# The second half of the last expert's down projection in two column quarters, each summed over all inner blocks by a K = 128 combine

**Profile.** One profiled execution on the slowest core, in us unless ns is written; L12 is line 12 of the kernel. 1 busy time (PEld: TensorE's weight loads), 2 busy tenths in 40 slices (PEclk: granted clock), 3 DMA queues, 4 the chain that ended last, 5 costly groups with the idle time before them and its releaser, 6 DMA issues.

```text
span 1390.8 us, 21692 instructions
## 1 busy us (share of the span) xinstructions
PE 1121.1 (81%) x8754; PEld 640.4 (46%) x8754; DVE 544.8 (39%) x1150; ACT 331.2 (24%) x610; POOL 33.1 (2%) x96
## 2 busy tenths in 40 slices
PE   8999999999999988676767767776767766667676
PEld 7888887878888733222222222222322222222222
DVE  5555566566665633322222322233232323222324
ACT  5554457666544210000000000000000000000002
POOL 1000000110001000000000000000000000000001
PEclk9999999999999999888898898898898998988989
DMA  7766663226785999999999999999999999999997
GB/s 225 261 211 182 176 171 122 92 91 207 269 293 173 407 424 425 426 427 424 426 428 426 427 424 426 427 427 426 427 424 426 427 427 426 427 424 428 427 424 306
DMA packets 93623, 481.20 MB, mean 346 GB/s; under 512 B 11719, under 2 KB 22093, under 8 KB 61454
## 3 DMA queue, kind: packets, MB, share of 16 engines
q1 hardware_dynamic: 93084, 478.22, 86.3%
q10 hardware_dynamic: 306, 2.11, 0.4%
q0 software_dynamic: 192, 0.31, 0.2%
HBM read 478.52 MB, written 2.10 MB: 346 GB/s over the span
## 4 chain that ended last, share of the span: by engine, by line
PE 45%; DMA 42%; ACT 4%; SPq 4%; DVE 3%; issue 2%; ACTq 0%; DVEq 0%
DMA gu<-in_w_up 40%; PE ps L580 7%; PE ps L582 7%; PE ps L581 7%; PE ps L1007 6%; PE ps L1062 5%; PE ps L981 4%; SPq L416 2%; DMA down<-in_w_down 1%; DVE w_lo L1563 1%; SPq L426 1%; PE ps L992 1%; PE ps L547 1%; ACT x_slots L1469 1%; PE ps L785 1%
## 5 line engine op out<-in xcount | busy, mean ns | idle before, releaser
L1007 PE MATMUL ps<-gu,xe 128*32 128x256 f32 x3968 | 304.2, 474 | 177.2 <-DMA gu<-in_w_up 177.2
L1007 PEld LDWEIGHTS ps<-gu,xe 128*32 128x32 f32 x3968 | 149.3, 135 | 352.0 <-DMA gu<-in_w_up 221.9
L2059 DVE TENSOR_TENSOR x_sum<-ps,x_sum 128x512 f32<-128x512 f32 x240 | 149.1, 684 | 317.5 <-PE ps L1019 317.5
L1563 DVE TENSOR_TENSOR w_lo<-w_raw,w_hi 128x1024 fp32r<-128x1024 f32 (+1 forms) x138 | 164.3, 1201 | 130.2 <-ACT w_hi L1182 127.3
L580 PE MATMUL ps<-w_hi,a_hi 128*128 128x512 f32 (+1 forms) x472 | 185.7, 393 | 0.9 <-DVE w_lo L1563 0.9
L581 PE MATMUL ps<-w_lo,a_hi 128*128 128x512 f32 (+1 forms) x472 | 182.1, 386 | 0.0
L582 PE MATMUL ps<-w_hi,a_lo 128*128 128x512 f32 (+1 forms) x464 | 179.1, 386 | 0.0
L1182 ACT ACTIVATE w_hi<-w_raw 128x1024 fp32r<-128x1024 f32 (+1 forms) x138 | 142.1, 1039 | 130.5 <-PE ps L582 112.4
L1062 PE MATMUL ps<-down,turned 128*32 128x512 f32 x976 | 119.5, 633 | 24.4 <-ACT turned L1482 24.4
L1476 ACT ACTIVATE sg<-ps 128x128 f32<-128x128 f32 x31 | 8.6, 278 | 547.6 <-PE ps L1007 547.6
L981 PE MATMUL ps<-x_res,hot 128*32 128x512 f32 x496 | 111.9, 1030 | 0.0
(11 more groups left out here) (325 smaller groups left out, 872.1 us busy)
## 6 DMA issues: line engine op xcount, KB each, us to landing
gu<-in_w_gate SPq DMA_DIRECT2D x60, 2048.0 KB, 29.8
gu<-in_w_up SPq DMA_DIRECT2D x59, 2048.0 KB, 34.3
down<-in_w_down SPq DMA_DIRECT2D x118, 1024.0 KB, 20.9
w_raw<-in_w_in SPq DMA_DIRECT2D x56, 512.0 KB, 3.9
w_raw<-in_w_out SPq DMA_DIRECT2D x32, 512.0 KB, 4.7
w_raw<-in_w_mem_kv SPq DMA_DIRECT2D x16, 512.0 KB, 3.9
down<-in_w_down SPq DMA_DIRECT2D x16, 512.0 KB, 10.9
gu<-in_w_up SPq DMA_DIRECT2D x7, 1024.0 KB, 12.1
```

The costliest lines, as they stand in the source:

```text
L1007: mm = pe.matmul(ps[5][j * SLOTS:(j + 1) * SLOTS, 0:2 * P].rearrange("s (m f) -> s m f", m=2), xe[:, k, :], gu[side][:, b, :, kk, j * P:(j ...
L1563: ve.tensor_tensor(w_lo[:, u % RING, :, 0:n], w_raw[:, u % RING, :, 0:n], w_hi[:, u % RING, :, 0:n], ALU.subtract).then_inc(S("w_split"), 1)
L2059: ins = ve.tensor_tensor(x_sum[:, t, cols], ps[g][:, :], (x_res if first else x_sum)[:, t, cols], ALU.add)
```

**Timings so far.**

| what | value |
|---|---|
| time, median of 3 | 1390.81 us (1390.64 to 1391.1) |
| the profiled execution, its own time | 1392.49 us |
| its span in the profile | 1390.8 us |
| PE busy | 1121.1 us, 81% of the span |
| DVE busy | 544.8 us, 39% |
| ACT busy | 331.2 us, 24% |
| mean granted TensorE clock | 0.927 |
| memory traffic | 481.20 MB, mean 346 GB/s |
| DMA queue q1 | 86.3% of 16 engines' span |

**Reference program.**

```python
def rms_norm(x, g):
    xf = x.astype(jnp.float32)
    y = xf * lax.rsqrt(jnp.mean(xf * xf, axis=-1, keepdims=True) + EPS)
    return (y * g.astype(jnp.float32)).astype(x.dtype)

# in hierarchical_moe: t is (256, 2048), combine (256, 32), w_down (32, 512, 2048)
a = jnp.einsum('td,edf->tef', t, w_gate)
u = jnp.einsum('td,edf->tef', t, w_up)
act = jax.nn.silu(a) * u * combine[:, :, None]
y = jnp.einsum('tef,efd->td', act, w_down)

# in reference
x = x + hierarchical_moe(rms_norm(x, norm_ffn[l]), ...)
return rms_norm(x, norm_final)
```

**Modification.** The first half (quarters 0 and 1) stays as it was, with shorter names. The second half is now loaded, projected and combined as quarters 2 and 3. For a quarter, the four inner blocks j each write their own group of 32 rows of the bank in one set of four matmuls with nothing accumulated; the combine contracts over all 128 rows and so also sums the four blocks. The loads of the half are eight of 128 x 512 instead of four of 128 x 1024. TensorE takes quarter 2 and then quarter 3, each as down, wait for the copy to `y_sb`, combine for t = 0, combine for t = 1; ScalarE makes one copy for each of the two. The square of quarter 2 of tile 1 moves from ScalarE to VectorE, ahead of the sum of tile 0.

```diff
--- before.py
+++ after.py
@@ -503,16 +503,20 @@
                     sp.dma_start(gu[1][:, b, m, q0:q1, :].rearrange("p k f -> p (k f)"),
                                  rows[:, (k0 + q0) * FE:(k0 + q1) * FE]).then_inc(
                                      S(f"last_loaded{part}"), 16)
-            for half in range(2):
-                cols = slice(half * D // 2, (half + 1) * D // 2)
-                for jj in range(2):
-                    for b, dst in enumerate((down0, down1)):
-                        if half == 0 and jj == 0:
-                            sp.wait_ge(S(f"down_used{b}"), total_1)
-                        j = 2 * b + jj
-                        sp.dma_start(dst[:, jj, cols],
-                                     w_down[0, EXPERTS - 1, j * P:(j + 1) * P, cols]).then_inc(
-                                         S(f"last_down{half}{jj}"), 16)
+            for jj in range(2):
+                for b, dst in enumerate((down0, down1)):
+                    if jj == 0:
+                        sp.wait_ge(S(f"down_used{b}"), total_1)
+                    j = 2 * b + jj
+                    sp.dma_start(dst[:, jj, 0:D // 2],
+                                 w_down[0, EXPERTS - 1, j * P:(j + 1) * P, 0:D // 2]).then_inc(
+                                     S(f"last_down{jj}"), 16)
+            for q in range(2, 4):
+                cols = slice(q * UN, (q + 1) * UN)
+                for j in range(NJ):
+                    sp.dma_start((down0, down1)[j // 2][:, j % 2, cols],
+                                 w_down[0, EXPERTS - 1, j * P:(j + 1) * P, cols]).then_inc(
+                                     S(f"last_down{q}"), 16)
             sp.wait_ge(S("gu_used1"), total_1)
             sp.dma_start(g_fin[:, D // 2:D], norm_final[D // 2:D].rearrange("(a d) -> a d", a=1).to_broadcast(
                 [P, D // 2])).then_inc(S("final_gain_loaded"), 16)
@@ -1083,25 +1087,40 @@
                                 start=(k == 0), stop=(k == KD - 1))
                     return mm
 
-                def down_half(half, bank):
+                def down_half(bank):
 
                     for jj in range(2):
-                        pe.wait_ge(S(f"last_down{half}{jj}"), 32)
+                        pe.wait_ge(S(f"last_down{jj}"), 32)
                         for q in range(2):
                             for b, w in enumerate((down0, down1)):
                                 rows = slice((2 * q + b) * SLOTS, (2 * q + b + 1) * SLOTS)
-                                j, n0 = 2 * b + jj, (2 * half + q) * UN
+                                j = 2 * b + jj
                                 mm = pe.matmul(ps[bank][rows, :], act_t[:, j * SLOTS:(j + 1) * SLOTS],
-                                               w[:, jj, n0:n0 + UN], start=(jj == 0), stop=(jj == 1))
+                                               w[:, jj, q * UN:(q + 1) * UN], start=(jj == 0),
+                                               stop=(jj == 1))
                     mm.then_inc(S("last_down_made"), 1)
 
-                def combine_half(half, t):
+                def down_quarter(q, bank):
+
+                    pe.wait_ge(S(f"last_down{q}"), 64)
+                    for j in range(NJ):
+                        mm = pe.matmul(ps[bank][j * SLOTS:(j + 1) * SLOTS, :],
+                                       act_t[:, j * SLOTS:(j + 1) * SLOTS],
+                                       (down0, down1)[j // 2][:, j % 2, q * UN:(q + 1) * UN],
+                                       start=True, stop=True)
+                    mm.then_inc(S("last_down_made"), 1)
+
+                def combine_half(t):
 
                     for q in range(2):
                         rows = slice(2 * q * SLOTS, 2 * (q + 1) * SLOTS)
-                        pe.matmul(ps[LAST_BANKS[t][2 * half + q]][:, :], turned_6[rows, t, :],
-                                  y_sb[rows, :], start=(half == 0 or t == 1), stop=True).then_inc(
-                                      S("last_combined"), 1)
+                        pe.matmul(ps[LAST_BANKS[t][q]][:, :], turned_6[rows, t, :],
+                                  y_sb[rows, :], start=True, stop=True).then_inc(S("last_combined"), 1)
+
+                def combine_quarter(t, q):
+
+                    pe.matmul(ps[LAST_BANKS[t][q]][:, :], turned_6[:, t, :], y_sb[:, :], start=(t == 1),
+                              stop=True).then_inc(S("last_combined"), 1)
 
                 def spread_gain(g):
 
@@ -1142,16 +1161,17 @@
                     S("bank6_turned"), 1)
                 residual(0, 3)
                 pe.wait_ge(S("bank6_copied"), n + 1)
-                down_half(0, 7)
+                down_half(7)
                 pe.wait_ge(S("last_y"), 1)
-                combine_half(0, 0)
-                combine_half(0, 1)
-                pe.wait_ge(S("last_added"), 1)
-                down_half(1, 0)
-                pe.wait_ge(S("last_y"), 2)
-                combine_half(1, 0)
+                combine_half(0)
+                combine_half(1)
                 pe.wait_ge(S("final_gain_copied"), 2)
-                combine_half(1, 1)
+                for q in (2, 3):
+                    pe.wait_ge(S("last_added"), q - 1)
+                    down_quarter(q, q - 2)
+                    pe.wait_ge(S("last_y"), q)
+                    combine_quarter(0, q)
+                    combine_quarter(1, q)
 
             gather_first()
             rank_all()
@@ -1513,11 +1533,11 @@
             sc.activation(turned_6[:, TT, :], ps[6][:, TT * P:(TT + 1) * P], ACT.Copy).then_inc(
                 S("bank6_copied"), 1)
 
-            def last_y(half, bank):
-
-                sc.wait_ge(S("last_down_made"), half + 1)
-                if half:
-                    sc.wait_ge(S("last_combined"), 2 * TT)
+            def last_y(made, combined, bank):
+
+                sc.wait_ge(S("last_down_made"), made)
+                if combined:
+                    sc.wait_ge(S("last_combined"), combined)
                 sc.activation(y_sb[:, :], ps[bank][:, :], ACT.Copy).then_inc(S("last_y"), 1)
 
             def last_square(count, t, g, src):
@@ -1527,16 +1547,14 @@
                 sc.activation(squares[:, :], src, ACT.Square, accum_out=chunk_ss[:, t, g:g + 1]
                               ).then_inc(S("final_squared"), 1)
 
-            last_y(0, 7)
+            last_y(1, 0, 7)
             for i, (t, g) in enumerate(((0, 0), (0, 1), (1, 0))):
                 sc.wait_ge(S("last_added"), i + 1)
                 last_square(i, t, g, x_sum[:, t, g * UN:(g + 1) * UN])
-            last_y(1, 0)
-            for g in (2, 3):
-                sc.wait_ge(S("last_combined"), 3 + g)
-                last_square(1 + g, 0, g, ps[LAST_BANKS[0][g]][:, :])
-            sc.wait_ge(S("last_added"), 5)
-            last_square(5, 1, 2, x_sum[:, 1, 2 * UN:3 * UN])
+            for q in (2, 3):
+                last_y(q, 2 * q, q - 2)
+                sc.wait_ge(S("last_combined"), 2 * q + 1)
+                last_square(1 + q, 0, q, ps[LAST_BANKS[0][q]][:, :])
             for i, (t, g) in enumerate(((0, 0), (0, 1), (1, 0))):
                 sc.wait_ge(S("final_rstd"), t + 1)
                 sc.wait_ge(S("gain_applied"), i + 1)
@@ -2160,12 +2178,14 @@
 
             ve.wait_ge(S("last_added"), 4)
             last_square(0, 1)
-            last_add(7, 1, 2)
-            last_sum(0, 5, 1)
+            last_add(6, 1, 2)
+            ve.wait_ge(S("last_added"), 5)
+            last_square(1, 2)
+            last_sum(0, 5, 2)
             last_add(8, 1, 3)
             ve.wait_ge(S("last_added"), 6)
-            last_square(1, 3)
-            last_sum(1, 6, 2)
+            last_square(2, 3)
+            last_sum(1, 5, 3)
             ve.wait_ge(S("final_gain_loaded"), 16)
             for t, g in ((0, 2), (0, 3), (1, 1), (1, 2), (1, 3)):
                 ve.wait_ge(S("final_rstd"), t + 1)
```

**Predicted.** The prediction took the kernel's end as a chain from the last down weights (1377.33 us) through down, copy and combine; a second round puts the last add 2.7 us later, so 1390.8 + 2.8 = 1393.6 us, range 1392.3 to 1394.7.

**Effect.** About level: a run takes 0.22% more time than it did.

| kernel | median, us | runs | range, us |
|---|---|---|---|
| before | 1390.58 | 14 | 1389.92 to 1391.67 |
| changed | 1393.64 | 14 | 1393.04 to 1394.88 |

The ratio of the times is 1.0022, with a 95% interval of 1.0015 to 1.003: the change costs about 3.1 us. The profiled execution of the changed kernel took 1393.05 us, with a span of 1391.3 us.

A forecast was written before the change was run, and what follows sets the result against it.

The forecast's parts named there:

- the sum of tile 0: On VectorE ahead of the last add: the prediction said this sum may cost 0.1 us.
- this term: Last add no longer queues behind another add: starts at about 1384.55 instead of 1381.89 us, 2.7 us later.
- The 128-row products cost twice: Combines of quarters 2 and 3: two products that can't share the array, 1.72 us, then two more, 1.99 with tail.
- That a pair must be neighbours in the program, one from each row half: Combine before: each pair of 64-row products lies in different row halves, runs side by side and costs about 0.86 us.
- ScalarE's squares hold the copy of quarter 2: Quarter 2's down can be done by 1377.1 us, but ScalarE copies only after its third square, ending about 1378.35.
- The loads don't bind: Second half's down loads in pieces of half the size don't bind, since quarter 3 is needed only at 1380.8 us.
- 1.72 + 1.11 = 2.83 us: On TensorE after quarter 2's copy: two products of 128 rows, 1.72 us, then the down of quarter 3, 1.11 us.
- a copy 0.15 us earlier: ScalarE's copy of quarter 2 at about 1378.35 us, against the copy at 1378.51 before: a gain of 0.15 us.
- the loss is above 0.2%: Whole kernel: slower by 0.2%, on the edge of "same"; chances 0.52 slower, 0.45 within 0.2%, 0.03 faster.

**Why the prediction was right.**

**The cause.** The change made one round of down, copy to y_sb and combine into two serial rounds, and took from the combine the side-by-side running of its 64-row products. Distances here are from the last expert's first copy to y_sb. For before they are taken from a second trace of the unchanged kernel, of an execution of 1390.52 us, near the median; the one printed above was of a late execution of 1392.49 us. The last combine ended 7.41 us after the first copy, and ends at 11.10 us in the changed kernel: 3.69 us more. Of these, 1.98 us are the second round: with both downs issued ahead of the combines and a second buffer for the copy, the distance fell to 9.12 us and the time from 1393.64 to 1391.63 us. The other 1.71 us are array time: four 128-row products took 3.70 us in that kernel, against 1.99 us for four 64-row products before. The granted clock was 1.00 in this stretch of all three traces.

**What was given back.** Before, VectorE's last add stood in line for 0.75 us behind the add ahead of it (second trace: combine done at 1379.18, add at 1379.93). In the changed kernel it starts 0.04 us after the combine. So 3.69 us on TensorE are 2.98 us at the last add. What follows it kept its length within the 0.1 us of the profile's span, and the end comes 2.9 us later; the medians differ by 3.06 us. The prediction had counted this term: it took the last add as the point to compare, and put it 2.7 us later, or 2.8 us with 0.1 us for the sum of tile 0, which stands ahead of that add. The sum cost nothing that can be seen: the add of quarter 2, with no sum ahead of it, also starts 0.04 us after its combine (1378.75 to 1378.79). Nor did the square that the change moved to VectorE cost anything: it ran from 1379.52 to 1380.21, and VectorE then waited until 1382.35.

**The 128-row products cost twice.** Forecast 1.72 us for two and 1.99 us with the tail; measured 1.98 us with the tail, twice; the 1.72 us are judged below. That two 64-row products ran at a time while the 128-row ones ran singly shows in the starts: two 64-row instructions started together, one 128-row instruction alone. That a pair must be neighbours in the program, one from each row half, was not borne out: with the two products of one half put next to each other the eight instructions still took 1.99 us. The Trainium skill's page TensorEngine Tiling (Array Packing), section Theoretical Speedup, gives up to 2x for a small dimension of at most 64; the traces agree, with eight instructions of 64 rows in 1.99 us and four of 128 rows in 1.98 us.

**ScalarE's squares hold the copy of quarter 2.** Forecast, and shown by moving that copy ahead of the third square: it came 0.81 us earlier, the last add 0.81 us, and the time fell from 1393.64 to 1392.69 us.

**The loads don't bind.** Forecast; with only the loads of the kernel before cut in two it took 1390.68 us against 1390.71 us, and in the changed kernel's trace no down of the second half shows a wait for a load.

**What was mis-sized.** Two terms inside the new chain missed in opposite ways, and it is luck that they nearly cancel. The copy of quarter 2 was forecast 4.92 us after the first copy (1378.35 less 1373.43) and came at 4.79 us. The stretch from the start of the first 128-row combine to the end of the down of quarter 3 was forecast as 1.72 + 1.11 = 2.83 us and took 3.02 us (1376.77 to 1379.79). Of the missing 0.19 us, 0.10 are the start of the row of products (with both downs ahead of the combines, and so none between them, the fifth instruction started 1.82 us after the first, 1377.62 to 1379.44), and 0.09 come with the switch to the 32-column down, which started 1.91 us after the first instruction. The Trainium skill's TensorEngine Tiling (Array Packing), section Key Properties, says that changing the tiling mode drains TensorE; the trace agrees only in part, as the down starts at 1378.68, ahead of the modelled end of the combine at 1378.75. Together the last add was forecast 11.1 to 11.2 us after the first copy (1384.55 less 1373.43, and 0.1 us for the sum of tile 0), and came at 11.14 us.

The larger miss is in what it was compared with. The prediction took the kernel before as waiting for the last weights, with the last add 8.46 us after the first copy, and credited the change with a copy 0.15 us earlier. That trace was of an execution 1.9 us above the later median, whose stream of expert weights had begun 2.5 us late. In the second trace of the same kernel the copy waited for the squares, at 4.79 us exactly as after the change, and the last add came at 8.16 us. Two more traces whose down was that of before, with the loads cut in two and with the combine's products in another order, had the copy at 4.92 and 4.84 us, behind a short wait for weights. So the gain at the copy was 0 to 0.13 us in these three and 0.29 us in the first. The loss is 2.9 us by the traces (3.06 us by the medians) where 2.8 us were forecast. That the time of 1393.64 us lies within 0.04 us of the forecast 1393.6 us is luck in part, as the 1390.8 us from which the forecast counted was 0.2 us above the later median of 1390.58 us. Whether the loss is above 0.2% stays open, as the forecast had it: the interval of the ratio, 1.0015 to 1.003, holds 1.002.

**What to carry to other kernels.**

Cutting a step in two can pay where the first piece runs inside a wait that is really there; here ScalarE's squares filled that time, and the second piece then added its own down, copy and hand-over to the chain (1.98 us). Count what a larger contraction takes from products that ran side by side (1.71 us), but read the cost at the next engine's queue: 0.7 us of the 3.7 us were absorbed by an add that had stood in line. Before a step of under 3 us is argued from a trace, compare that trace's own time with the median: the size of a wait for a transfer may belong to that one execution (the copy behind it came between 4.79 and 5.08 us in four traces).

**What the runs showed that was not expected.**

The combine before takes rows 0 to 63, 64 to 127, 0 to 63 and 64 to 127 in turn. With both tiles of one row half put next to each other in the program, the four 64-row products still took 1.99 us for eight instructions, although neighbours needed the same rows. Two instructions started together from the first on (at 1376.47, then at 1377.00). The first completion was seen at 1.16 us, by the start of ScalarE's square, and the second, by VectorE's start, only at 2.02 us; the third, for which ScalarE's next square waited, at 2.06 us (1378.53). So the product that ran beside the first was not the second in the program. This fits products of the other row half starting ahead of their turn, with completions reported in program order, but it was not isolated. The order of such products then costs nothing in array time, and it can delay the engine that waits for one of them: the last add started 3.50 us after the second copy, against 3.37 us in the second trace of the unchanged kernel.
